# Reordering the second layer's attention on TensorE, ScalarE and VectorE

**Profile.** One profiled execution on the slowest core, in us unless ns is written; L12 is line 12 of the kernel. 1 busy time (PEld: TensorE's weight loads), 2 busy tenths in 40 slices (PEclk: granted clock), 3 DMA queues, 4 the chain that ended last, 5 costly groups with the idle time before them and its releaser, 6 DMA issues.

```text
span 365.7 us, 6159 instructions; the slowest of 8 cores (363.3 to 365.7 us)
## 1 busy us (share of the span) xinstructions
PE 351.7 (96%) x2042; PEld 290.9 (80%) x2042; DVE 254.0 (69%) x484; ACT 201.2 (55%) x318; POOL 9.3 (3%) x17
## 2 busy tenths in 40 slices
PE   6999999999999999999999999999999989999893
PEld 5788798987888888888888988898787765578672
DVE  1698479786885785577659557877459557798623
ACT  3793747537726725462654348274365338675922
POOL 2100300000000000000000000000000010000000
PEclk9699999999999999999999999999999999999999
DMA  6995183201311310131122013122307999930001
GB/s 136 342 328 193 50 196 121 95 23 59 115 59 58 117 57 2 57 115 60 57 86 89 2 58 117 57 87 87 116 3 228 326 335 289 347 142 2 0 2 57
DMA packets 12014, 42.72 MB, mean 117 GB/s; under 512 B 1248, under 2 KB 1520, under 8 KB 11856
## 3 DMA queue, kind: packets, MB, share of 16 engines
q1 hardware_dynamic: 11232, 39.35, 32.6%
q0 software_dynamic: 752, 2.99, 3.2%
HBM read 41.81 MB, written 0.52 MB: 116 GB/s over the span
## 4 chain that ended last, share of the span: by engine, by line
PE 89%; ACT 3%; DVE 3%; issue 2%; DMA 2%; DVEq 0%; SPq 0%; ACTq 0%
PE ps L457 17%; PE ps L459 16%; PE ps L458 16%; PE ps L481 7%; PE ps L568 7%; PE ps L514 4%; PE ps L742 4%; PE ps L482 3%; PE ps L532 2%; DMA x_raw<-x_t 2%; PE ps L504 2%; PE ps L468 2%; PE ps L778 1%; PE ps L542 1%; PE ps L830 1%
## 5 line engine op out<-in xcount | busy, mean ns | idle before, releaser
L457 PE MATMUL ps<-h,w_hi 128*128 128x512 f32 x224 | 89.9, 401 | 0.0
L459 PE MATMUL ps<-h,w_lo 128*128 128x512 f32 x224 | 87.5, 391 | 0.0
L458 PE MATMUL ps<-h,w_hi 128*128 128x512 f32 x224 | 87.2, 389 | 0.0
L459 PEld LDWEIGHTS ps<-h,w_lo 128*128 128x128 f32 x224 | 42.0, 188 | 9.1
L457 PEld LDWEIGHTS ps<-h,w_hi 128*128 128x128 f32 x224 | 42.1, 188 | 8.5 <-issue 0.2
L458 PEld LDWEIGHTS ps<-h,w_hi 128*128 128x128 f32 x224 | 42.1, 188 | 8.2 <-issue 0.2
L1252 DVE TENSOR_TENSOR w_lo<-raw,w_hi 128x1024 fp32r<-128x1024 f32 x33 | 39.8, 1220 | 2.2 <-ACT w_hi L914 2.0
L481 PE MATMUL ps<-h,w_hi 128*128 128x384 f32 x128 | 38.7, 369 | 0.2 <-issue 0.2
L914 ACT CAST w_hi<-raw 128x1024 fp32r<-128x1024 f32 x34 | 35.1, 1038 | 1.5 <-PE ps L459 1.5
L482 PE MATMUL ps<-h,w_lo 128*128 128x192 f32 x128 | 32.1, 251 | 0.0
L1351 DVE TENSOR_TENSOR fs<-ps,rstd 128x1024 f32<-128x1024 f32 x8 | 9.8, 1224 | 23.8 <-PE ps L459 19.6
(11 more groups left out here) (263 smaller groups left out, 644.9 us busy)
## 6 DMA issues: line engine op xcount, KB each, us to landing
raw<-weights SPq DMA_DIRECT2D x38, 512.0 KB, 4.2
w_q<-weights SPq DMA_DIRECT2D x4, 1024.0 KB, 11.7
x_raw<-x_t SPq DMA_DIRECT2D x7, 512.0 KB, 11.8
raw<-weights SPq DMA_DIRECT2D x1, 2048.0 KB, 11.4
w_gate_late<-weights SPq DMA_DIRECT2D x1, 2048.0 KB, 23.3
w_out<-weights SPq DMA_DIRECT2D x1, 2048.0 KB, 28.8
w_q<-weights SPq DMA_DIRECT2D x1, 2048.0 KB, 14.8
raw<-weights SPq DMA_DIRECT2D x1, 1024.0 KB, 15.1
```

The lines of the kernel that those rows point to most:

```text
L457: pe.matmul(dst, w[0], v[0], start=start, stop=False)
L458: pe.matmul(dst, w[0], v[1], start=False, stop=False)
L459: return pe.matmul(dst, w[1], v[0], start=False, stop=stop)
```

**Old kernel.**

| | before |
|---|---|
| median of 3 runs | 367.36 us |
| profiled execution, slowest core's time | 367.36 us |
| its span in the trace | 365.7 us |
| TensorE (PE) busy | 351.7 us, 96% |
| VectorE (DVE) busy | 254.0 us, 69% |
| ScalarE (ACT) busy | 201.2 us, 55% |
| chain that ended last | PE 89%, ACT 3%, DVE 3%, issue 2%, DMA 2% |
| PE busy in 326.3 to 330.7 us | 3.61 of 4.40 us |
| PE busy in 342.0 to 348.3 us | 4.51 of 6.30 us |

**Computes.**

```python
def swa_sink_mixer(h, w_in, sinks, w_out):
    proj = h @ w_in
    q, k, v, gate = jnp.split(proj, [...], axis=-1)
    ...
    logits = einsum(q, kb) * B_HEAD_DIM ** -0.5 - alibi_slopes * dist
    m = jnp.maximum(jnp.max(logits, axis=-1, keepdims=True), sink)
    e = jnp.exp(logits - m)
    p = e / (jnp.sum(e, axis=-1, keepdims=True) + jnp.exp(sink - m))
    out = einsum(p, vb)
    return (out * jax.nn.silu(gate)) @ w_out
# around it: x = x + rmsnorm(swa_sink_mixer(rmsnorm(x, ...), ...), ...)
```

**Modification.** On TensorE the third gate pass of the first half moves ahead of the first pair's logits; the last gate pass of the second half moves behind the last transposes of the probabilities; the second quad's values move ahead of those transposes, and the third quad's values behind the first gated output's transposes. On ScalarE the high parts of the last two output blocks move from ahead of the second pair's exponentials to behind the second high part of the gated output. On VectorE the low parts of these blocks move behind the last gating, and the copies, scalings and gatings are put in the matching order. No arithmetic is changed, added or removed.

```diff
@@ TensorE
+            gates_by_token(0, range(2, 3))
             logits_of(0)
-            gates_by_token(0, range(2, 4))
+            gates_by_token(0, range(3, 4))
             logits_of(1)
             gates_by_token(1, range(0, 1))
             turn_probs(0)
             turn_probs(1)
-            gates_by_token(1, range(1, 4))
+            gates_by_token(1, range(1, 3))
             turn_probs(2)
             values_of(0)
+            values_of(1)
             turn_probs(3)
-            values_of(1)
+            gates_by_token(1, range(3, 4))
+            turn_output(0)
             values_of(2)
-            turn_output(0)
             values_of(3)
             turn_output(1)
             out_b(0)
@@ ScalarE
             probs_by_key(0)
             probs_by_key(1)
-            late_high_part(BLK_OUT_B + 6)
-            late_high_part(BLK_OUT_B + 7)
             exp_logits(2)
             exp_logits(3)
             a.preload_act_table_set("silu_and_others")
@@ ScalarE
             output_high(0)
             output_high(1)
+            late_high_part(BLK_OUT_B + 6)
+            late_high_part(BLK_OUT_B + 7)
             output_high(2)
             output_high(3)
@@ VectorE
             sums(0)
             inverse_sums(0)
+            late_probs(2)
+            scale_values(0)
+            scale_values(1)
+            late_probs(3)
+            sums(1)
+            inverse_sums(1)
+            gate_output(0)
+            gate_output(1)
+            scale_values(2)
+            output_low(0)
+            gate_output(2)
+            scale_values(3)
+            output_low(1)
+            gate_output(3)
             late_low_part(BLK_OUT_B + 6)
             late_low_part(BLK_OUT_B + 7)
-            late_probs(2)
-            scale_values(0)
-            sums(1)
-            late_probs(3)
-            inverse_sums(1)
-            gate_output(0)
-            scale_values(1)
-            scale_values(2)
-            gate_output(1)
-            output_low(0)
-            scale_values(3)
-            gate_output(2)
-            output_low(1)
-            gate_output(3)
             output_low(2)
             output_low(3)
```

**Outcome.** About level: a run takes 0.25% less time than it did.

| | before | after |
|---|---|---|
| median of all runs | 367.36 us (19 runs) | 366.68 us (19 runs) |
| after / before, 95% interval | | 0.9975 [0.9963, 0.9986] |
| profiled execution, slowest core's time | 367.36 us | 367.27 us |
| its span in the trace | 365.7 us (core 7) | 365.7 us (core 4) |

The ratio is a gain of 0.9 us (0.0025 x 367.36), between 0.5 and 1.4 us: the change made the kernel faster by a quarter of a per cent.

What follows compares the result with a forecast made beforehand. It took TensorE to bound the kernel nearly everywhere, with only its idle time between 326 and 348 us to win. Terms of -1.0 and +0.3 us summed to -0.7 us, giving 366.7 us, range 365.8 to 367.5.

Steps and rivals of the forecast that it cites:

- The early gate pass: Ahead of the first logits on TensorE: fills a 0.79 us wait, but starts logits and second maxima 0.8 to 0.9 us later.
- Second exponentials 1.0 us earlier: On ScalarE without the two casts of 2.01 us: start at about 339.4 instead of 340.48 us.
- table load, SiLU and gated transposes come forward by as much: After the second exponentials: these steps come earlier by the same 1.0 us, the first gated transpose to about 345.5 us.
- From the first gated transposes to the output passes, +0.3 us: Two value products instead of one before the output passes: the stretch grows from 1.8 to about 2.1 us.
- The moved casts and splits run under the output passes and hold nothing back: Under the first output passes, pure TensorE work: moved casts and splits should be done before the fourth pair of blocks.
- the danger: Strongest slower case: logits slip 1.4 us and moved splits delay the third output's low part; some 0.5 us added, 367.9 us.
- The sum: Whole change: -1.0 us at the exponentials and +0.3 us before the output passes give -0.7 us.

**Why the prediction was right.**

The forecast was 366.7 us and the median is 366.68 us, from a sum of -0.7 us, against -0.88 us in the trace and -0.9 us (0.5 to 1.4 us won) by the ratio. Its direction and mechanism held; two terms of the sum were mis-sized, in opposite directions. (Times "from the mark" count from the transposes that swap the keys, ahead of all that changed. The change has three parts: the high and low parts of the last two output weight blocks, made later; one gate pass, six matmuls on TensorE, put ahead of the first logits; and a new order of the last gate pass, the value products and the first gated transposes, called the new tail.)

**The main cause is the pair of weight casts taken from ahead of the second exponentials.** With them alone moved (and their low parts on VectorE), the first output pass starts 1.45 us earlier than in the kernel before (20.49 against 21.94 from the mark), and the kernel took 366.19 us, ratio 0.9972 [0.9944, 0.9999]. With all else of the change and the casts put back, it starts 0.32 us later than before and the ratio is 1.0025 [1.0002, 1.0048]. ScalarE works in its program's order: in the kernel before, the maxima were ready at 12.05 us from the mark, but ScalarE ended the copies of the probabilities and then ran the two casts, 2.01 us together, from 12.25 us on, and the chain of exponentials, table load, SiLU, gating and transposes hung behind. The Trainium skill ("PSUM — Partial Sum Buffer", section "Engine vs sequencer instructions") calls the queues of ScalarE and VectorE strict FIFO. The trace agrees: the exponentials started 2.27 us behind the start of the maxima with the casts ahead of them and 0.26 us behind in the changed kernel (0.36 us with the casts alone moved, when the copies of the probabilities end first).

**The early gate pass: said to fill a 0.79 us wait but to delay the logits and the maxima by 0.8 to 0.9 us.** Right in kind, too large: 0.62 us. The forecast's own figures give as much, a pass of 1.4 us less the wait of 0.79 us; its 0.8 to 0.9 us doesn't follow from them. (The 0.79 us is that of one core; the other seven waited 0.70 us.) In the trace the pass took 1.57 us from its start to that of the logits, of which 0.95 us had been there anyway (the wait, and the tail of the transposes before it). The delay did pass on in full, 0.62 us at the second maxima, and through VectorE, as forecast: TensorE started the second pair's logits 0.74 us earlier than before (6.53 against 7.27 us from the mark), but VectorE, with the two weight splits (2.36 us together) behind the late first maxima, came to their bias at 9.92 instead of 9.30 us. So a filled wait of TensorE was no gain, since the logits it delayed feed the chain that ends last: with this pass put back behind the logits, the rest of the change kept, the output passes started 0.53 us earlier (20.53 against 21.06), and with the old tail the pass cost 0.07 us (20.56 against 20.49).

**Second exponentials 1.0 us earlier.** They came 1.39 us earlier. This step was off in size, because the slip was 0.62 and not 0.9 us; the 2.0 us between the maxima and the exponentials were won as forecast (2.27 less 0.26). The step after it, that table load, SiLU and gated transposes come forward by as much, held: 1.37 and 1.38 us.

**From the first gated transposes to the output passes, +0.3 us for a second value product between them.** This was the term that was sized worst on the losing side: +0.50 us (1.76 to 2.26), and the cause was half seen. TensorE did not need the time. VectorE's new order has the scaling of the third quad (the third group of four heads) ahead of the first output's low part; the scaling waited 0.95 us for the value product that now stands behind the transposes, and the low part, whose input was ready at 347.02 us of core 4's span, ran behind it at 347.64 us. The output pass waits for this low part. With these two operations swapped on VectorE and both value products left in place, the stretch is 1.76 us again, with the output pass 0.50 us earlier.

**The moved casts and splits run under the output passes and hold nothing back.** Right. From the first output pass to the last statistics it is 10.39 us before and 10.36 us after on core 4, within the 0.1 us by which the cores of one kernel spread there. In the changed kernel the third output's low part, said to be the danger, was done 1.7 us before its pass, which starts at 354.32 us of core 4's span; the timeline shows the split, the high part, the low part and the pass:

```profile
349.53 2.36 DVE L1580 TENSOR_TENSOR late_r<-w_q,raw_r 128x1024 fp32r<-128x1024 f32 x2 [0.15 <-ACT raw_r L1137]
...
351.70 0.37 ACT L1209 CAST o_hi<-ps 128x256 fp32r<-128x256 f32 x1 [1.31 <-PE ps L867]
...
352.17 0.42 DVE L1671 TENSOR_TENSOR o_lo<-ps,o_hi 128x256 fp32r<-128x256 f32 x1 [0.28 <-ACT o_hi L1209]
...
354.32 0.48 PE L457 MATMUL ps<-raw_r,o_hi 128*128 128x512 f32 x1
```

**The sum.** Predicted -1.0 + 0.3; measured -1.38 + 0.50 = -0.88 us. The errors, 0.4 us too little won and 0.2 too little lost, partly cancelled. That the forecast met the median to 0.02 us is luck: the two medians differ by 0.68 us, the ratio says 0.9, and cores of one execution differ by more.

**What the forecast did not see** is that two of the three parts are no help. With the casts and their low parts alone moved the output passes start at 20.49 us from the mark, with the early gate pass added at 20.56, with the new tail added instead at 20.53, with all three at 21.06 us. With the first part alone the exponentials won 1.91 us but the gated transposes only 1.44 us: they start 1.43 us behind the SiLU in the other five kernels of this comparison, and 1.90 us here. TensorE came to the transposes of the third quad's probabilities straight behind its gate passes, at 15.59 us, though their exponentials had ended at 13.89 us, and the reciprocals of the row sums, which VectorE works out behind the copies of the fourth quad's, started only at 18.11 us, 1.27 us behind the SiLU. So once the casts were gone, the order of TensorE and VectorE set the next limit; which of the two the new tail relieves was not tested apart. The tail without the early pass does bring the gated transposes forward, to 18.27 us, and takes 2.26 us from there to the output passes instead of 1.76; with the early pass the table load starts 0.53 us later, the transposes stand at 18.80 whichever tail is used, and only the cost is left. The times of these kernels (ratios 0.9972, 0.9973, 0.9962, 0.9975, with intervals that overlap) don't separate them; the marks in the traces do. A kernel with the casts moved, the new tail, VectorE's two operations swapped and no early pass was not run.

**What to carry to other kernels.**

Work without a near deadline, such as a weight cast, belongs behind the chain on an in-order engine and not in front of it, even where it seems to sit in idle time: what counts is whether the chain's next input can arrive before it is done. Filling a wait of the busiest engine is no gain in itself, if the work put there delays the producer of the chain. When an operation is moved on one engine, look on the others for an operation that now waits for it and stands in front of a ready one; to measure such shifts under the noise of a whole kernel, take times from a mark just ahead of the change.

**What the runs showed of the hardware that was not expected.**

Cores that run the same program reached the same point of the attention up to 3.2 us apart in one execution (324.18 us on core 6, 327.36 us on core 4), over three times the effect studied. The windows of the changed kernel show where it comes from (us, then PE, PEld, DVE, ACT and POOL busy with counts, granted clock, DMA share, GB/s); first core 4, then core 6:

```profile
9.00:18.00 9.00, 6.07 (x24) 3.91 (x22) 4.32 (x4) 5.16 (x6) 0.68 (x1) 1.00 0.97 276
18.00:36.00 18.00, 17.88 (x72) 14.57 (x72) 16.39 (x15) 13.38 (x14) 1.07 (x3) 0.91 0.87 284
...
9.00:18.00 9.00, 8.11 (x32) 5.70 (x33) 5.78 (x6) 7.07 (x8) 1.75 (x3) 1.00 1.03 344
18.00:36.00 18.00, 18.00 (x79) 14.57 (x78) 16.45 (x18) 12.08 (x14) 0.00 (x0) 1.00 0.78 262
```

While the inputs load, core 4 moves 276 GB/s with TensorE busy 6.07 of 9 us and core 6 moves 344 GB/s with 8.11 us; core 4 then had a mean granted clock of 0.91 over 18 us, and 72 matmuls against 79. From 36 to 100 us the two run alike, TensorE busy for 63.92 of 64 us on both. That the slower loading leads to the lower clock is not shown. Up to the first output pass the stretch studied repeats within 0.03 us from core to core, but for the one core 0.1 us off in two of the kernels, which is what made differences of 0.07 us readable.
